# Another order of ScalarE's and VectorE's work at the end of the merge and in the front of a hybrid attention and DeltaNet trunk

**Trace summary.** One profiled execution on the slowest core, in us unless ns is written; L12 is line 12 of the kernel. 1 busy time (PEld: TensorE's weight loads), 2 busy tenths in 40 slices (PEclk: granted clock), 3 DMA queues, 4 the chain that ended last, 5 costly groups with the idle time before them and its releaser, 6 DMA issues.

```text
span 1920.0 us, 27942 instructions
## 1 busy us (share of the span) xinstructions
PE 1853.1 (97%) x11465; PEld 1586.6 (83%) x11465; DVE 1433.9 (75%) x1642; ACT 1127.0 (59%) x1258; POOL 87.7 (5%) x156
## 2 busy tenths in 40 slices
PE   6999999999999999998999999999999999999996
PEld 5879898999978789996887888888878878888884
DVE  4986276654348773575889979989789898898997
ACT  2465344534233664445776767767677777677773
POOL 5101000000040010001000000000000000000000
PEclk9999999999999999998999999999999999999998
DMA  6223274555421332552999999999999999999993
GB/s 173 88 80 112 68 218 134 160 159 176 139 76 61 92 106 68 162 179 69 361 370 350 372 331 336 373 340 371 344 323 373 352 357 364 303 376 365 343 371 130
DMA packets 260488, 457.02 MB, mean 238 GB/s; under 512 B 32218, under 2 KB 111274, under 8 KB 260356
## 3 DMA queue, kind: packets, MB, share of 16 engines
q1 hardware_dynamic: 258966, 454.74, 68.8%
q10 hardware_dynamic: 1390, 0.44, 0.1%
HBM read 452.11 MB, written 3.04 MB: 237 GB/s over the span
## 4 chain that ended last, share of the span: by engine, by line
PE 46%; DVE 7%; ACT 1%; issue 1%; DVEq 0%; ACTq 0%
PE ps L360 46%; DVE wl L391 4%; DVE resid L2593 2%; ACT wh L385 0%; PE ps L665 0%; ACT xgl L2532 0%; DVE oh L2543 0%; DVE stats L599 0%; DVE hT L2565 0%; DVE resid L2861 0%; DVE htokl L2758 0%; DVE resid L2866 0%; DVE experts L2549 0%; ACT xgh L2532 0%; ACT htokh L2720 0%
## 5 line engine op out<-in xcount | busy, mean ns | idle before, releaser
L391 DVE TENSOR_TENSOR wl<-ring,wh 128x2048 fp32r<-128x2048 f32 x385 | 880.6, 2289 | 229.4 <-ACT wh L385 226.0
L385 ACT ACTIVATE wh<-ring 128x2048 fp32r<-128x2048 f32 x385 | 740.3, 1924 | 307.0 <-PE ps L360 306.9
L360 PE MATMUL ps<-wh,xgh 128*128 128x512 f32 x896 | 355.6, 397 | 5.4 <-ACT xgl L2532 3.1
L360 PE MATMUL ps<-wh,xgl 128*128 128x512 f32 x896 | 350.1, 391 | 0.0
L360 PE MATMUL ps<-wl,xgh 128*128 128x512 f32 x896 | 349.7, 390 | 0.0
L360 PE MATMUL ps<-hPh,ringr 128*128 128x288 f32 x1024 | 231.3, 307 | 0.0
L360 PEld LDWEIGHTS ps<-wh,xgh 128*128 128x128 f32 x896 | 168.6, 188 | 44.8 <-DVE wl L391 5.7
L360 PEld LDWEIGHTS ps<-wh,xgl 128*128 128x128 f32 x896 | 168.6, 188 | 36.2
L360 PEld LDWEIGHTS ps<-wl,xgh 128*128 128x128 f32 x896 | 168.8, 188 | 33.3
L360 PEld LDWEIGHTS ps<-hPh,ringr 128*128 128x128 f32 x1024 | 172.8, 192 | 6.1 <-issue 3.0
L360 PE MATMUL ps<-hPl,ringr 128*128 128x288 f32 x512 | 153.2, 299 | 0.0
(11 more groups left out here) (424 smaller groups left out, 2637.9 us busy)
## 6 DMA issues: line engine op xcount, KB each, us to landing
ring<-in_moe_w SPq DMA_DIRECT2D x336, 1024.0 KB, 5.8
ring<-in_w_in SPq DMA_DIRECT2D x38, 1024.0 KB, 5.2
ring<-in_ffn_w SPq DMA_DIRECT2D x33, 1024.0 KB, 5.2
ring<-in_w_out SPq DMA_DIRECT2D x8, 1024.0 KB, 9.3
ring<-in_w_in SPq DMA_DIRECT2D x32, 128.0 KB, 3.1
ring<-in_w_oa SPq DMA_DIRECT2D x16, 256.0 KB, 5.6
ring<-in_w_ob SPq DMA_DIRECT2D x8, 512.0 KB, 7.7
resid<-in_x_prompt SPq DMA_DIRECT2D x1, 1024.0 KB, 5.1
```

The costliest lines, as they stand in the source:

```text
L360: ins = nc.tensor.matmul(*a, **k)
L385: nc.scalar.activation(wh[:, k % WS, :], ring[:, s:s + SLOT], ACT.Copy).then_inc(hi_ready, 1)
L391: ins = nc.vector.tensor_tensor(wl[:, k % WS, :], ring[:, s:s + SLOT], wh[:, k % WS, :].bitcast(F32), ALU.subtract)
```

**Timings so far.**

- median of 3 runs: 1924.93 us
- the profiled execution: 1921.73 us, span 1920.0 us
- TensorE busy: 1853.1 us, 97%
- VectorE busy: 1433.9 us, 75%
- ScalarE busy: 1127.0 us, 59%
- mean granted TensorE clock: 0.986 of full speed
- `L385`, ScalarE, high part of a unit: x385, 1924 ns each
- `L391`, VectorE, low part of a unit: x385, 2289 ns each
- TensorE's waits from 100 to 150 us: 4.2 us in 2 waits for the emptying of turned probabilities (L1258)
- TensorE's waits from 310 to 345 us: 3.1 us in 1 wait for the sum of the streams (L676)

**Computes.**

```python
def token_mixer(h, ...):
    qa, ka, va, qi, ki, wi, qkv_b, a_b, b_b, z_b, gates = jnp.split(h @ w_in, SPLIT_POINTS, axis=-1)
    o_a = dsa_attention(qa, qi, wi, k_all, v_all, ik_all, P)      # top-k softmax attention: p @ v
    c, conv_new = causal_conv(qkv_b, conv_buf, conv_w)            # silu of a 4-tap convolution
    qb, kb = l2norm(q part of c), l2norm(k part of c)             # needs sums of squares
    o_b, s_new = gated_delta_rule(qb, kb, vb, g, beta, s0)
    ...
    y = (g_a * (o_a @ w_oa) + g_b * (o_b @ w_ob)) @ w_out
    return y, ...

h = layer_norm(DEEPNORM_ALPHA * h + y, ln1_g[l], ln1_b[l])
f = swiglu(h, ...) if l % 2 == 0 else moe_ffn(h, ...)             # layer 0 dense, layer 1 top 2 of 8 experts
h = layer_norm(DEEPNORM_ALPHA * h + f, ln2_g[l], ln2_b[l])
```

**Patch.** In the merge's last step, ScalarE squares stream tile 6 ahead of the last `split_high`, and it takes the square root's activation ahead of the squares of tiles 4 and 5. VectorE does the last `split_low` behind all stream tiles instead of ahead of tiles 6 and 7. In the front, ScalarE evacuates conv tile 9 and empties the second block of turned probabilities ahead of two SiLUs with squares, and does `pair_high(6)` behind these. No operation is added or left out.

```diff
                     evac(P_CV + 8)
-                    pair_high(act, l, 6)
                     exps_sample()
+                    evac(P_CV + 9)
+                    turned(1)
                     silu_square(0)
                     silu_square(1)
-                    evac(P_CV + 9)
-                    turned(1)
+                    pair_high(act, l, 6)
                     silu_square(2)
                     evac(P_CV + 10)
                     pair_high(act, l, 7)
...
                     for j in range(N_MERGE):
+                        last_unit = j == N_MERGE - 1
+                        if last_unit:
+                            stream_square(act, q, KD - 2)
                         split_high(act, u0 + j + AHEAD)
-                        if j >= KD // 2:
-                            stream_square(act, q, 2 * j - KD)
-                            stream_square(act, q, 2 * j - KD + 1)
                         if j == N_MERGE - AHEAD:
                             nc.scalar.activation(std[:, 0:1], std[:, 0:1], ACT.Sqrt)
+                        if j >= KD // 2:
+                            if not last_unit:
+                                stream_square(act, q, 2 * j - KD)
+                            stream_square(act, q, 2 * j - KD + 1)
...
                     for j in range(4):
-                        split_low(dve, u0 + 4 + AHEAD + j)
+                        if j < 3:
+                            split_low(dve, u0 + 4 + AHEAD + j)
                         for m in (2 * j, 2 * j + 1):
                             new_stream(dve, q, m, m % 4, 2 * ALPHA)
                             if m >= 2:
                                 add_square(dve, q, m - 1)
                             if 1 <= m < KD - 1:
                                 add_stream(dve, q, m)
+                    split_low(dve, u0 + 4 + AHEAD + 3)
```

**After the run.** About level: a run takes 0.39% less time than it did.

The changed kernel took 1916.49 us, median of 6 runs (1915.09 to 1918.10); the kernel before took 1923.31 us in the same rounds. The ratio is 0.9961, 95% interval 0.9951 to 0.9972: 6.8 us faster. The profiled execution took 1917.99 us, span 1916.3 us, against 1921.73 and 1920.0 us before.

The account below looks back on a forecast made before the run. Single waits of TensorE, once per layer in the merge and once in the front, were taken to bound the kernel. 6.4 (merges) + 5.0 (fronts) = 11.4 us, less 1 for new small waits, gave 1914.5 us, range 1908.5 to 1920.5.

Parts of the forecast that it names:

- The merge's step: Merge: with stream tiles before VectorE's last weight split, the stage ends at 326.4, not about 329.6: 3.2 us per layer.
- The front's local step: Front: TensorE's 3.88 us idle between turned groups falls to some 0.3; gain 1.9 us first layer, 3.1 second, together 5.0.
- The step that failed: After fronts and merges: later stages wait for these as before, so all 11.4 us, less 1, reach the end.
- The other side: Front: pair 6's split too late for VectorE, conv tiles 3 us late per layer, 1930 us; slower by over 0.3%: 0.03.

**Why the prediction was right on the merge and too high on the rest.**

**Main cause.** The kernel is 6.8 us faster (ratio 0.9961, 0.9951 to 0.9972), in the main because VectorE computes the last two stream tiles of each merge as soon as TensorE's products are done, and splits the last weight unit behind them. Each merge went from 60.97 and 60.83 us to 57.62 and 57.63, 6.55 us in both. With that one move of VectorE alone, and all else as before, the merges took 57.64 us each and the kernel 5.7 us less than before. Of the 6.55 us, 5.0 are the new order's; the rest is half clock that no longer falls on TensorE's sums.

**The merge's step was right, its size by some luck.** The prediction had stream tile 6 at 320.1 us, tile 7 at 323.3 and the end of the stage at 326.4 (its terms add up to 326.5), with the moved split as the last work of it: a gain of 3.2 us per layer. The trace has 319.90, 323.11 and 326.45, and 3.35 and 3.20 us. TensorE's sums waited another 0.43 us for the sum of squares, which cost nothing, as VectorE's split ended later than they did. But the old end of the stage, from which it reckoned, held a part that the order doesn't set: TensorE had run the four sums at a granted clock of 0.72 (326.33 to 329.63 us), after 3.1 us of idle time. In two merges of the old order with the same idle time but the sums at full clock, in a second profile of the kernel before and in the kernel with the front's change alone, the merge took 60.14 us. Against the 57.6 us of the new order that is 2.5 us a layer and not 3.2; the other 0.8 and 0.7 us are the clock's.

**The front's local step was right in its idle time, and its size hung on the clock.** The idle time between the turned groups was forecast to fall from 3.88 to 0.3 us and fell to 0.34; VectorE, busy up to its copy of the sums, was to keep all but 1.9 us in the first layer, and the front tail became 1.80 us shorter. The front tail runs from VectorE's softmax work to its first work in the delta stage. The second layer was put at 3.1 us; its front tail gave 1.44, as 3.4 us of half clock, from 682 us on, now stood where TensorE was the last engine.

**The step that failed** is "What follows waits for these stages as before, so I expect all of it at the end". In the profiled executions the delta stages, which follow the fronts, took the front's gain back: 112.60 us each instead of 111.09 and 111.12, so that of 3.24 us from the front tails 0.25 us reached the merges (what the timed executions say of it stands below). No wait took it: TensorE was idle for 1.2 us in each delta stage, before and after. Its granted clock was at half for 6.8 us in each instead of 3.4, with TensorE busy all through these stretches and as the limiting engine. Over all the kernels that leave delta's code alone, delta took 109.57 us with no time at half clock, 111.09 to 111.15 with 3.4 us, and 112.60 to 112.68 with 6.8 us: 1.5 us for each such stretch, twice over. The kernel before, profiled twice, shows both of the last two values in its second layer. So in the profiles the forecast's 6.4 us for the merges arrived and its 5.0 us for the fronts in the main didn't. The time came out only 2.0 us above the forecast 1914.5 us although one of the two terms in the main failed; that is in part luck.

What the front's new order is worth hangs on where a stretch at half clock falls. With 3.4 us of it in the tail the new order takes 38.51 to 38.54 us and the old one 38.63 to 38.86, almost the same. In the new order the stretch stood behind VectorE's copy of the sums, from 147.5 us in the first layer of the kernel with the front alone, where TensorE is last; in the old order it began at 129.5 us, just behind the 3.88 us of idle time and ahead of the product for which VectorE then waited 2.41 us. With none in the tail the new order takes 36.95 to 36.97 us; the old order was never measured without one, so the two aren't compared at full clock. In the full change a low stretch came up in the delta stage instead.

The Trainium skill, "TensorE: Matmul & The Clock Gate", section "Part 1: The HAM clock gate (the "warmup" mystery)", says that TensorE has two clock levels, 1.2 and 2.4 GHz, that its activity is what releases the throttle, and that the monitor's window runs on freely and isn't reset as a kernel starts. On the levels and the freely running window the traces agree: granted clocks of 0.50 and 1.00 in the stretches that lie within one level, and low stretches at different places in two executions of one kernel (3.4 and 6.8 us in the second front tail of the kernel before). Busy time alone doesn't tell when the clock falls here: in the delta stage of the full change it fell with TensorE busy 2.00 of 2.00 us in each stretch from 226 to 236 us.

**The other side.** The fear that the split of pair 6 comes too late for VectorE didn't come true: ScalarE's part of it ended at 131.90 us, VectorE took it up at 133.95, and VectorE's chain of conv tiles ran without a break to 146.73 us, 0.11 us later than before.

**What stays open.** The profiled executions differ by 3.7 us, the timed medians by 6.8 us. The experts' stage took 1038.6 and 1039.1 us in two profiles of the kernel before, and 1040.8 to 1041.4 us in six profiles of kernels with some part of the change, whichever it was; they also have about 5 us more at half clock in it (11.6 to 12.7 us against 6.2 and 7.6 up to 1895 us), one stretch of it near 890 to 895 us (granted clock 0.60 in the full change from 890 to 894 us, 1.00 before). Whether the change brings these stretches about isn't shown.

Timed executions leave no stage times, but each has its mean granted clock on record, rounded to 0.001, and those at a higher clock are as a rule shorter. At 0.987 the kernel before took 1922.2 us on average (15 executions, 1920.7 to 1924.4), the full change 1917.6 (5 executions, 1914.6 to 1919.7), and the kernel with VectorE's move alone 1917.7 (4 executions): 4.7 and 4.6 us, near the merges' 5.0 us at equal clock. The full change's clock was 0.988 on average over its 14 executions and that of the kernel before 0.986 over 58, so the rest of the medians' difference goes with the clock. Its three executions at 0.991 took 1911.9 to 1912.5 us, so the profiled one isn't its best, and low stretches that the profiles show need not be in every execution.

Nor is it settled how much the front's edit brings by itself. Alone it measured 3.1 us less (ratio 0.9987, 0.9978 to 0.9997), more than the 0.25 us that its stages gave in the full change; the clock's stretches had fallen elsewhere in it, and its second layer had none in front tail and delta. The merge's edit alone measured 5.1 us less, and with both the kernel took 6.8 and, measured again, 8.1 us less. So the timed medians leave room for 1.7 to 3.0 us from the front, where the profiles show 0.25.

**What to carry to other kernels.**

Where a tile that the next stage waits for stands behind work for a later stage in an engine's order, put the tile first and the other work last; then check what now ends the stage, since the moved work can set the bound for the gain: here the split ended at 326.14 us and TensorE's sums at 325.71. When TensorE limits a stretch, read its granted clock beside its waits, before and after: when idle time is taken away in one stage, a stretch at half clock can turn up in another, and the gain goes with it without a new wait anywhere. Weigh a gain of 1 to 2 us only by stage times at equal clock, and from more than one profile.

**What the runs showed of the hardware.**

- TensorE's granted clock fell to half in delta while TensorE was busy in every stretch from 226 to 238 us: in the full change within a run of 40 small products (64 x 64) between dense ones, and in the kernel before just behind the same run. Being busy didn't keep it up. With nine dense products put among the small ones the low stretch lasted 6.8 us all the same; it began at 232.5 instead of 228.5 us, but this delta stage had also begun 1.8 us later.
- Idle time didn't settle it either. In six merges of the old order TensorE waited 3.08 to 3.10 us ahead of the four sums; in four of them the granted clock then fell to half during the sums, in two it stayed at 1.00.
- One stretch of 3.4 us at half clock costs 1.5 us of stage time where TensorE limits (delta 109.57, 111.11 and 112.60 us with none, one and two; 114.03 and 115.58 us with two and three in the kernel with the products spread), and nothing where VectorE does: with VectorE's split alone changed, the first merge took 57.64 us without such a stretch and the second 57.64 us with one, at 806 to 810 us.
- The same instructions had the low stretch in different places in different executions: the changed front's first tail took 36.95 and 36.97 us in the two profiles of the full change, and 38.54 and 38.51 us in two other kernels with the same front.
